# Later weight requests and casts, a shift summed apart from its scale in halves, and a longer lead of the first block

**Profile.** The page is one execution under the profiler, slowest core; times in us unless marked ns, Lnnn a source line. Parts: engine busy times, 40 slices in busy tenths (PEclk is TensorE's granted clock), DMA queues, the critical chain, the costliest instruction groups (busy, mean ns, idle before and its releaser), DMA issues.

```text
span 2539.5 us, 41538 instructions; the slowest of 8 cores (2508.7 to 2539.5 us)
## 1 busy us (share of the span) xinstructions
PE 2425.4 (96%) x13057; PEld 1163.9 (46%) x13314; DVE 1387.9 (55%) x2534; ACT 927.1 (37%) x1649; POOL 206.6 (8%) x292
## 2 busy tenths in 40 slices
PE   3999999999989999899999999999999999999998
PEld 2444444444434444444444444444444444444444
DVE  5564456445268368368368377386386485433343
ACT  2221321122434444444544445445444443322211
POOL 1000100000100100100100100100100101000000
PEclk9999999999989999999999999999999999999999
DMA  9898969659879899698776556656555555865653
GB/s 266 215 233 215 271 151 263 191 156 314 237 158 237 237 249 239 191 250 221 236 235 215 204 201 208 216 186 207 209 199 196 208 188 169 287 211 185 220 187 129
DMA packets 136306, 545.20 MB, mean 215 GB/s; under 512 B 16416, under 2 KB 18720, under 8 KB 123552
## 3 DMA queue, kind: packets, MB, share of 16 engines
q1 hardware_dynamic: 129328, 499.45, 60.0%
q0 software_dynamic: 6192, 43.00, 11.8%
q10 hardware_dynamic: 576, 0.09, 0.0%
HBM read 516.78 MB, written 94.37 MB: 241 GB/s over the span
## 4 chain that ended last, share of the span: by engine, by line
PE 84%; DMA 9%; DVE 3%; issue 2%; SPq 1%; ACT 1%; DVEq 0%; POOL 0%; ACTq 0%; POOLq 0%
PE psum_all L533 22%; PE psum_all L547 22%; PE psum_all L571 19%; PE psum_all L697 4%; PE psum_all L593 4%; PE psum_all L600 4%; DMA fw<-wf_s 2%; PE psum_all L609 2%; DMA cs<-rope_s 2%; DMA xre<-x 1%; PE psum_all L488 1%; DMA mw<-wm_s 1%; PE psum_all L611 1%; DMA xin<-x 1%; DMA xin<-x1s 1%
## 5 line engine op out<-in xcount | busy, mean ns | idle before, releaser
L533 PE MATMUL psum_all<-hF,fw 128*128 128x512 bf16 x2240 | 542.1, 382 | 17.0 <-ACT hF L869 6.3
L547 PE MATMUL psum_all<-hF,fw 128*128 128x512 bf16 x2234 | 540.7, 382 | 3.7 <-issue 1.3
L571 PE MATMUL psum_all<-fw,act 128*128 128x512 bf16 x2252 | 529.1, 381 | 15.7 <-DMA fw<-wf_s 6.4
L879 ACT ACTIVATE tg<-psum_all 128x512 f32<-128x512 f32 x352 | 209.7, 596 | 711.7 <-PE psum_all L533 695.9
L1122 DVE SCALAR_TENSOR_TENSOR tg<-tg,psum_all 128x512 f32<-128x512 f32 x352 | 240.7, 684 | 278.7 <-ACT tg L879 277.3
L571 PEld LDWEIGHTS psum_all<-fw,act 128*128 128x128 bf16 x2288 | 219.8, 98 | 276.3 <-issue 32.3
L533 PEld LDWEIGHTS psum_all<-hF,fw 128*128 128x128 bf16 x2288 | 219.2, 98 | 272.7 <-issue 30.3
L547 PEld LDWEIGHTS psum_all<-hF,fw 128*128 128x128 bf16 x2288 | 219.5, 99 | 258.9 <-issue 16.2
L1128 DVE SCALAR_TENSOR_TENSOR act<-tg,psum_all 128x512 bf16<-128x512 f32 x352 | 240.8, 684 | 74.9 <-PE psum_all L547 68.9
L1139 DVE TENSOR_TENSOR ob<-psum_all,G 128x512 f32<-128x512 f32 x112 | 74.8, 686 | 150.0 <-ACT tg L886 149.2
L600 PE MATMUL psum_all<-mw,hM 128*128 128x512 bf16 x496 | 121.8, 383 | 9.6 <-DMA mw<-wm_s 8.7
(11 more groups left out here) (157 smaller groups left out, 2395.6 us busy)
## 6 DMA issues: line engine op xcount, KB each, us to landing
fw<-wf_s SPq DMA_DIRECT2D x320, 512.0 KB, 6.4
mw<-wm_s SPq DMA_DIRECT2D x56, 1024.0 KB, 9.9
fwe<-wf_s SPq DMA_DIRECT2D x96, 512.0 KB, 4.3
stg<-w_cond SPq DMA_DIRECT2D x36, 1024.0 KB, 13.8
xre<-x SPq DMA_DIRECT2D x36, 512.0 KB, 11.4
wf_s<-w_ffn POOLq DMA_DIRECT2D x17, 1024.0 KB, 13.0
fw<-w_ffn POOLq DMA_DIRECT2D x32, 512.0 KB, 11.1
wf_s<-fw SPq DMA_DIRECT2D x32, 512.0 KB, 15.0
```

Of the source, the lines that this page charges most:

```text
L533: mt = P.matmul(bank(b), lhsT=w3[:, kk, 0:128], rhs=h[:, kk, :], start=(kk == 0), stop=(kk == 7))
L547: mt = P.matmul(bank(b + 1), lhsT=w3[:, kk, 128:256], rhs=h[:, kk, :], start=(kk == 0), stop=(kk == 7))
L571: mt = P.matmul(bank(tt), lhsT=acts[i][:, f, tt * 128:(tt + 1) * 128], rhs=wt[:, (f - f0) * 512:(f - f0 + 1) * 512], start=(f == 0), stop= ...
L879: A.activation(out=tg[(gi - 1) % 2][:], in_=bank(2 * (p % 2)), func=AF.Tanh, scale=0.5).then_inc(s_tanh, 1)
```

**Timings so far.**

| quantity | before |
|---|---|
| time, median of 3 | 2548.9 us (2539.51 to 2821.25) |
| the profiled execution | 2540.53 us |
| its span, slowest core | 2539.5 us |
| spans of the 8 cores | 2508.7 to 2539.5 us |
| granted TensorE clock, slowest core, fastest core | 0.991, 0.998 |
| TensorE matmul busy | 2425.4 us (96%) |
| VectorE, ScalarE, GpSimd busy | 1387.9, 927.1, 206.6 us |
| HBM traffic over the span | 241 GB/s |

**Computes.**

```python
# D_MODEL=1024, BATCH=8, SEQ=4096, DEPTH=1, D_FF=2816
mod = (silu(c) @ w_cond + b_cond)                 # 9*D per sequence
sh1, sc1, gt1, sh2, sc2, gt2, sh3, sc3, gt3 = split(mod, 9)
h = rmsnorm(x, norm_pre[0]) * (1 + sc1) + sh1
gate, up = split(h @ ffn_w_in[0], 2)
x = x + 0.5 * gt1 * rmsnorm((silu(gate) * up) @ ffn_w_out[0], norm_post[0])
h = rmsnorm(x, norm_pre[1]) * (1 + sc2) + sh2
y = concat(sliding_window_attention(h), hgrn2(h)) @ w_mix_out   # projections of h by w_mix_in, rotary q and k
x = x + gt2 * rmsnorm(y, norm_post[1])
h = rmsnorm(x, norm_pre[2]) * (1 + sc3) + sh3
gate, up = split(h @ ffn_w_in[1], 2)
x = x + 0.5 * gt3 * rmsnorm((silu(gate) * up) @ ffn_w_out[1], norm_post[2])
```

**Modification.** Weight and cast requests: the mixer's weight tile K and the rotary table are asked for at step 19 of the "g" phase instead of out steps 7 and 10, the out tile O0 at step 3 of the next job instead of out step 11, Q and Y one and two out steps later; staged conditioning weights two steps later, and loads and stores of residuals one step later. The casts of K and O0 for the mixer come at gate step 20 and out step 10 of job 1 instead of out step 10 of job 1 and out step 3 of job 2, and the casts of the second feed-forward in jobs 3 to 5 are drawn into the "g" steps 2 to 20.

Start: the first shift is summed into a tile of its own (brow), so its sums no longer wait for TensorE's use of the scale's; TensorE adds it up in two halves into banks of their own, and each half of the normed block is moved when its half of the shift is there. The first casts of weight tiles wait for staged tiles 6 and 7 instead of 5, 6 and 7. The second block's squares and norms come between the first steps instead of ahead of them.

Lead: in job 0 the first block goes six steps ahead instead of three, in job 1 four instead of three, and the second block is transposed after step 4 (job 0) and step 2 (job 1), each with one more step of the first block behind it.

```diff
@@ -49,13 +49,15 @@
 
 
 
+
+LEAD = {0: 6, 1: 4}
 SEQ = []
 STEPS = []
 for _j in range(NJ):
     if NBK[_j] == 1:
         SEQ.append([(f, 0) for f in range(NF)])
     else:
-        SEQ.append([(f, i) for i in range(2) for f in range(3)] + [(f, i) for f in range(3, NF) for i in range(2)])
+        SEQ.append([(f, i) for i in range(2) for f in range(LEAD[_j])] + [(f, i) for f in range(LEAD[_j], NF) for i in range(2)])
     STEPS.append([(n, i, ci) for n in range(2) for i in range(NBK[_j]) for ci in range(6)])
 STEPS[LAST] = [(0, 0, ci) for ci in range(6)] + [(1, 0, tt) for tt in range(4)]
 
@@ -127,13 +129,17 @@
 FSQ = {1: {47: 0, 48: 1, 50: 2, 51: 3}, 2: {47: 0, 48: 1, 53: 2, 54: 3}}
 
 
-MIX_CASTS = {(1, 1): "F", (1, 5): "V", (1, 9): "G", (1, 13): "Q", (1, 17): "Y", (1, 32): "K", (2, 25): "O0", (3, 2): "O1"}
-CASTS = {3: (6, 11, 16, 21, 26, 31), 4: (3, 9, 15, 21, 27, 31), 5: (4, 10, 16, 22, 28)}
+MIX_CASTS = {(1, 1): "F", (1, 5): "V", (1, 9): "G", (1, 13): "Q", (1, 17): "Y", (1, 20): "K", (1, 32): "O0", (3, 2): "O1"}
+CASTS = {3: (5, 8, 11, 14, 17, 20), 4: (2, 6, 10, 13, 16, 19), 5: (2, 6, 10, 14, 18)}
 WHEN = {}
 for _at, _tab in (("pe", PE_AT), ("act", ACT_AT), ("dve", DVE_AT)):
     for _name, (_first, _dist) in _tab.items():
         for _t in range(4):
             WHEN[_at, _name, _first + _dist * _t] = _t
+
+SQ1 = {1: (0,), 2: (1, 2), 3: (3,)}
+
+H0 = {0: ("act", 1), 1: ("act", 2), 2: ("dve", 1), 3: ("dve", 2), 4: ("act", 3), 5: ("act", 4), 6: ("dve", 3), 7: ("dve", 4)}
 
 RES_AT = {1: (1, 7, 12, 18), 2: (1, 4, 6, 9, 11, 14, 16, 19)}
 
@@ -218,6 +224,7 @@
         s_q1, s_qt, s_dec, s_kt, s_x2, s_k2t = sem("q_silu"), sem("q_tilde"), sem("decay"), sem("k_tilde"), sem("x_decay"), sem("k2")
         s_st, s_scm, s_red, s_reps, s_cat2 = sem("state"), sem("scores_masked"), sem("rec_sumsq"), sem("rec_eps"), sem("rec_cat")
         s_ym, s_yeps, s_yres = sem("mix_scaled"), sem("mix_eps"), sem("mix_res")
+        s_modh, s_sh0 = sem("mod_matmul_half"), sem("shift_half")
         s_acc, s_modc, s_setup, s_rt, s_mc = sem("mod_sum"), sem("mod_used"), sem("dve_setup"), sem("rope_table"), sem("mix_const")
 
         s_xpw, s_opw, s_rpw, s_ypw, s_zero = sem("x_root"), sem("out_root"), sem("rec_root"), sem("mix_root"), sem("zeroed")
@@ -505,6 +512,15 @@
                 mt.then_inc(s_mod, 1)
                 modn[0] += 1
 
+            def shift_matmuls(banks):
+
+                for hf in range(2):
+                    P.wait_ge(s_acc, 31 + hf)
+                    for c in range(4 * hf, 4 * hf + 4):
+                        mt = P.matmul(bank(banks[hf])[:, c:c + 1], lhsT=brow[:, c * 128:(c + 1) * 128], rhs=onesf[:, 0:1], start=True, stop=True)
+                    mt.then_inc((s_modh, s_mod)[hf], 1)
+                modn[0] += 1
+
             def mods_free():
                 if modn[0]:
                     P.wait_ge(s_modc, modn[0])
@@ -521,13 +537,13 @@
                 elif j:
                     P.wait_ge(s_osq, OI[j - 1, 1, NBK[j - 1] - 1, b])
                     P.wait_ge(s_ob, OI[j - 1, 1, NBK[j - 1] - 1, b])
-                else:
-                    P.wait_ge(s_modc, 2)
+                elif p == 0:
+                    P.wait_ge(s_modc, 1)
                 q = NQ["F", j, i]
                 for kk in range(8):
                     if f == 0:
-                        if q == 0 and kk >= 4:
-                            P.wait_ge(s_hev0, kk - 3)
+                        if q == 0:
+                            P.wait_ge(s_hev if H0[kk][0] == "act" else s_hev0, H0[kk][1])
                         else:
                             P.wait_ge(s_hev, hev(q, kk))
                     mt = P.matmul(bank(b), lhsT=w3[:, kk, 0:128], rhs=h[:, kk, :], start=(kk == 0), stop=(kk == 7))
@@ -543,6 +559,8 @@
                 elif j:
                     P.wait_ge(s_osq, OI[j - 1, 1, NBK[j - 1] - 1, b + 1])
                     P.wait_ge(s_ob, OI[j - 1, 1, NBK[j - 1] - 1, b + 1])
+                elif p == 0:
+                    P.wait_ge(s_modc, 2)
                 for kk in range(8):
                     mt = P.matmul(bank(b + 1), lhsT=w3[:, kk, 128:256], rhs=h[:, kk, :], start=(kk == 0), stop=(kk == 7))
                 mt.then_inc(s_up, 1)
@@ -813,14 +831,14 @@
             norm_T(0, (0, 1, 2, 3), (X0, X1, Y0, Y1))
             P.wait_ge(s_setup, 3)
             mod_matmuls(1, (0,))
-            mod_matmuls(0, (1,))
+            shift_matmuls((1, 3))
             for j in range(NJ):
                 for p, (f, i) in enumerate(SEQ[j]):
                     gate(j, f, i, p)
                     if i == NBK[j] - 1:
                         behind(j, 2 * f)
                     up(j, f, i, p)
-                    if NBK[j] == 2 and p == 2:
+                    if NBK[j] == 2 and p == LEAD[j] - 2:
                         q = NQ["F", j, 1]
                         mods_free()
                         P.wait_ge(s_hev, hlast[0])
@@ -1023,10 +1041,11 @@
 
             for tt in range(4):
                 x_square(0, tt)
+            A.wait_ge(s_modc, 1)
+            A.wait_ge(s_sh0, 1)
+            h_move(0, (0, 1), hF, 0)
             A.wait_ge(s_modc, 2)
-            h_move(0, range(0, 4), hF, 0)
-            for tt in range(4):
-                x_square(1, tt)
+            h_move(0, (4, 5), hF, 0)
             for j in range(NJ):
                 for p, (f, i) in enumerate(SEQ[j]):
                     if i == 0:
@@ -1034,7 +1053,10 @@
                     gate_tanh(j, f, i, p)
                     if NBK[j] == 2 and j and p == 0:
                         x_square(NQ["F", j, 1], 3)
-                    if NBK[j] == 2 and p == 2:
+                    if j == 0:
+                        for tt in SQ1.get(p, ()):
+                            x_square(1, tt)
+                    if NBK[j] == 2 and p == LEAD[j] - 2:
                         h_move(NQ["F", j, 1], range(8), hF2, 0)
                     if i == NBK[j] - 1:
                         before(j, 2 * f + 1)
@@ -1075,12 +1097,12 @@
 
             def mod_sum(v, q, t):
                 n0 = 16 * MI[v] + 4 * q
-                if q == 0 and MI[v]:
+                if q == 0 and MI[v] > 1:
                     V.wait_ge(s_mod, MI[v])
                 for k in range(2):
                     for hf in range(2):
                         n = n0 + 2 * k + hf
-                        dst, kk = acc[:, hf * 512:(hf + 1) * 512], 2 * q + k
+                        dst, kk = (acc if MI[v] != 1 else brow)[:, hf * 512:(hf + 1) * 512], 2 * q + k
                         src = t[:, k, hf * 512:(hf + 1) * 512]
                         if kk == 0:
                             V.tensor_scalar(out=dst, in0=src, scalar1=ca[:, 0:1], scalar2=None, op0=ALU.mult).then_inc(s_acc, 1)
@@ -1472,19 +1494,20 @@
                 mod_sum(1, q, stg[q])
             for q in range(4):
                 V.wait_ge(d_stg[4 + q].h, 16)
-                if q == 0:
+                mod_sum(0, q, stg[4 + q])
+                if q == 1:
                     mod_fin(1, (0,))
-                mod_sum(0, q, stg[4 + q])
-            mod_fin(0, (1,))
-            V.wait_ge(s_modc, 2)
-            for dc in range(4, 8):
-                V.wait_ge(s_tT, dc // 2 + 1)
-                V.tensor_scalar(out=hF[:, dc, :], in0=bank16(X0 + dc // 2)[:, dc % 2 * 512:dc % 2 * 512 + 512], scalar1=a_col[:, 0, dc:dc + 1], scalar2=sh_col[:, 0, dc:dc + 1],
-                                op0=ALU.mult, op1=ALU.add).then_inc(s_hev0, 1)
-            for tt in range(4):
-                x_eps(1, tt)
-            for tt in range(4):
-                x_norm(1, tt)
+            V.wait_ge(s_modc, 1)
+            V.wait_ge(d_cols, 32)
+            for hf, done, fin in ((0, s_modh, s_sh0), (1, s_mod, s_modc)):
+                V.wait_ge(done, hf + 1)
+                c = slice(4 * hf, 4 * hf + 4)
+                V.tensor_tensor(out=sh_col[:, 0, c], in0=bank((1, 3)[hf])[:, c], in1=bcol[:, 0, c], op=ALU.add).then_inc(fin, 1)
+                V.wait_ge(fin, hf + 1)
+                for dc in (4 * hf + 2, 4 * hf + 3):
+                    V.wait_ge(s_tT, dc // 2 + 1)
+                    V.tensor_scalar(out=hF[:, dc, :], in0=bank16(X0 + dc // 2)[:, dc % 2 * 512:dc % 2 * 512 + 512], scalar1=a_col[:, 0, dc:dc + 1],
+                                    scalar2=sh_col[:, 0, dc:dc + 1], op0=ALU.mult, op1=ALU.add).then_inc(s_hev0, 1)
             for j in range(NJ):
                 for p, (f, i) in enumerate(SEQ[j]):
                     if i == 0:
@@ -1492,11 +1515,17 @@
                     if NBK[j] == 2 and j and p == 1:
                         x_norm(NQ["F", j, 1], 3)
                     silu(j, f, i, p)
+                    if j == 0:
+                        for tt in SQ1.get(p - 1, ()):
+                            x_norm(1, tt)
                     if NBK[j] == 2 and j and p == 0:
                         x_eps(NQ["F", j, 1], 3)
                     if i == NBK[j] - 1:
                         before(j, 2 * f + 1)
                     ffn_act(j, f, i, p)
```

(39 more changed lines are left out.)

**Forecast.** TensorE, busy 96% of the span, was taken as the bound. Start 3, tanh 4, leads 3 and fewer boundary requests 10 to 14 us, less some for casts, made about 22 us off some 2544: 2522 us, range 2499 to 2547.

**Outcome.** Run time stayed within half a per cent, up by 0.4%.

The changed kernel takes 2556.5 us (median) against 2546.6 us of the kernel before: a ratio of 1.004, 95% interval 1.0022 to 1.0059. It is slower by a little, well inside 2%, and the forecast was 2522 us. (Some runs of either kernel are disturbed, with one die at a lower clock, and above 2700 us; ratios and spans here leave them out, medians don't.)

The account below looks back on a forecast made before the run.

Parts of the forecast that it names:

- The casts, drawn together: Gate steps: denser casts would give back some of the 10 to 14 us from fewer boundary requests; no size given.
- the start: Before the first matmul: earlier shift sums, then limited by staged loads, would gain an estimated 3 us.
- the first tanh: First step: the tanh no longer behind a square waiting for a load; about 4 of 6.2 us under tg goes.
- the leads: Longer leads would hide half of the 6.3 us of waits under hF, about 3 us.
- Fewer requests at the job boundary: Jobs 2 to 5: would take away about 10 to 14 us of the late transfer waits.
- 31.3 us of transfer waits: Jobs 2 to 5: 11.8 us attention result, 8.7 us mixer weights, 4.4 us rotary results, 6.4 us feed-forward tiles.
- a risk: At the start: first weight casts leave up to 6 us later and may land just in time.
- The rival that the prediction named: Late casts starve job 0, denser casts delay tiles and x in jobs 3 to 5: about 2575 us; no separate chance.
- The 114.1 us without a matmul: TensorE's time without a matmul; a gain could come only from this and the lower clock after some waits.

**Why the prediction was wrong.**

The prediction said 2522 us, and the kernel took 2556.5 us, a loss of 0.4%. The main cause of the loss is the denser cast table of jobs 3 to 5: the casts share the DMA engines with the weight tiles of the feed-forward, these land late, and TensorE waits for them. Put into the kernel before and nothing else, the table costs 0.67% (interval 0.46 to 0.88%); taken out of the changed kernel, it gives back 0.75% (0.56% without one execution of 2575.7 us). But even without it the changed kernel takes 0.9988 of the time before (0.9966 to 1.0009), some 3 us less and not the 22 us forecast, so the gain expected from the later requests failed as well. With both request orders crossed with both cast tables, the mean over the cores of jobs 3 to 5, and of TensorE's waits for feed-forward tiles in them, is:

| | casts at old steps | casts drawn together |
|---|---|---|
| old requests | 571.0 us, waits 0.3 us | 590.8 us, waits 21.5 us |
| later requests | 572.0 us, waits 8.7 us | 601.5 us, waits 37.5 us |

Start and leads are those of the change in all four; the mixer's casts stand at their old steps in the first cell only.

- **The casts, drawn together, were to give back some of the gain.** This is the step that failed. The forecast of 22 us is 3 + 4 + 3 us for the start, the first tanh and the leads, and 12 us, the middle of the 10 to 14 us for the later requests; the cost of the casts stands in it at nothing. It measured 19.8 us with the old requests and 29.5 us with the later ones, about the whole forecast gain or more. How it works was in the trace: the casts' queue went from 28.2% to 45.4% of the DMA engines in most of job 3, the landing of a feed-forward tile from 9.7 to 17.5 us, and TensorE's waits for tiles from 6.4 to 46.5 us over the whole kernel. The Trainium skill's page "DMA: Bandwidth & Descriptors", section "Queues, rings and completion order", states that each DMA engine takes turns, packet by packet, between the queues it has work for, so an issue on GpSimd's queue is not behind SyncE's loads but beside them; the shares of the two queues agree with that, and no run here shows a single packet's turn.
- **The danger could have been read from the profile of before, if not its size.** The gate steps are where SyncE also loads x and moves residuals. In 930 to 960 us, in the gate steps of job 4, the kernel before already had a DMA share of 0.97. Bringing the casts closer there leaves the other transfers to come later.
- **Fewer requests at the job boundary were to remove 10 to 14 us of 31.3 us of transfer waits in jobs 2 to 5.** The waits went, and the time did not. In the changed kernel the 11.8 us for the attention result, 8.7 us for mixer weights and 4.4 us for rotary results are gone. The later requests took the attention wait; the rotary wait goes with either change. The mixer weights' wait went with the cast table: in the kernel before with that table alone it is gone, and with the old table and the later requests 10.4 us of it are there. Tile waits took their place, from the requests too: with the casts at their old steps, tile waits grew from 0.3 to 8.7 us in the mean and the later requests leave jobs 3 to 5 at 572.0 us, against 571.0 us with the old ones. A request moved away from one boundary still crosses the same DMA engines. The 31.3 us were also too many: 4.4 of the 6.4 us of tile waits lie in job 1.
- **The start, the first tanh and the leads were to gain about 10 us.** Right in direction, and in part by luck. Up to the first step of job 2 the slowest core gained 17.0 us and the mean core 13.3 us. With start and leads alone the stretch takes 548.1 us in the mean, 5.5 us less than the 553.6 us of a run on the same chip whose first two jobs are those of before; with the later requests as well it takes 543.2 us, a gain that the prediction did not credit to these jobs. The first gate product itself ends only 2.0 us earlier, for it waits 2.71 us for its own weight tile, whose cast now leaves later; the prediction had named that as a risk and estimated 3 us for the start. The 4 us for the tanh did not come: the waits for VectorE's gate result went from 6.2 to 5.6 us, because VectorE was late again at 101 us, behind its work for the rotary table. The waits for the moved normed block went from 6.3 us to none, twice what was expected of the leads.
- **Job 2 was left out of the sum.** It lost 5.9 us on the slowest core, with waits for feed-forward tiles of 4.5 us; with the old requests it takes 137.7 us in the mean, with the later ones 143.5 us. Here the requests do cost time themselves.
- **The rival that the prediction named** (late tiles, in job 0 and through denser casts in jobs 3 to 5) is what happened in jobs 3 to 5. Its price of 31.3 us, by doubling the transfer waits, was near the tile waits that came (40.1 us more), which is luck, for the transfer waits it doubles are others; and the other waits that fell and the start paid for part of it. In job 0, where it also expected starvation, TensorE waited 2.7 us for the casts.

The 114.1 us without a matmul, in which the prediction looked for its gain, are probably in part missing records: that core's profile has 13057 of 13314 matmuls, and the six cores with every record have 76 to 95 us.

On the slowest core the account closes: -17.0 us up to job 2, +5.9 us in job 2, +24.4 us in jobs 3 to 5, +0.5 us after, in sum +13.8 us beside +13.7 us between the spans. Some of the 24.4 us is clock. After the longest wait, of 12.28 us, eight matmuls took 3.57 us (1.2 GHz) instead of 1.89 us (2.4 GHz).

Dense casts cost 10 us more with the later requests than with the old ones. In waits, the later requests add 16.0 us for tiles to the dense casts and take away 7.5 us for the attention result (7.8 to 0.3 us in the mean). Which of the moved requests does it stays open. The trace shows residual loads and stores ahead of the late tile in SyncE's order, each slow to issue; moving these alone was not tried.

**What to carry to other kernels.**

When background copies are moved within a kernel, read the DMA share and the landing time of the loads on the critical path in the stretch that receives them, not only in the stretch that loses them. A wait that vanishes from the list is worth nothing until the stretch as a whole is shorter. Here three waits vanished and the stretch grew by 24 us. Casts spread over the whole job, its out steps included, were better than the same casts drawn into two thirds of it to clear the boundary: 571.0 against 590.8 us for three jobs, with all else but the mixer's casts alike.

**What the runs showed of the hardware.**

- A full set of DMA engines can also slow the issuing. Of SyncE's DMA issues from job 3 on, on the slowest core of the changed kernel, 4 of 242 took over 1 us where the DMA engines had been under 60% busy in the 5 us before, and 34 of 252 where they had been over 90% busy, the longest 9.07 us (worked out from the trace); the median rose only from 0.32 to 0.38 us. Ahead of the late tile three such issues took 3.35, 4.14 and 1.12 us, and the tile's load was issued 3.6 us after its buffer was free, before its own 27.57 us began. In program order on one queue a slow store delays a load that nothing else holds back.
- The cores didn't lose alike. Those that had been fast lost most (core 5 went from 2508.7 to 2553.2 us, core 0 from 2511.8 to 2550.0 us), while cores 1 and 2, slow before, gained 5.4 and 4.2 us. The mean span grew by 17.1 us, the slowest by 13.7 us. The trace shows what the two groups had to win: in jobs 3 to 5 of the kernel before the four slow cores waited 19 to 21 us for the attention result and the mixer's weights, and the four fast ones 2 to 3 us. In the changed kernel none waits over 0.4 us for these, and all eight wait 33 to 43 us for tiles. Why the cores of the kernel before fell into these two groups was not tried.
